# Two halves of a per-sample state read placed in two column groups of TensorE's array

### Which function is being tuned?

```python
# retention, one token:            S = g*S + k^T v ;            o = q S
# mLSTM, one token:                C = f*C + i * k v^T ;        h = (q C) / max(|q.n|, e^-m)
S = S * state_decay + jnp.einsum('bhsd,bhsv->bhdv', kc * k_decay, vc)
o = ... + jnp.einsum('bhtd,bhdv->bhtv', qc, S) * q_decay
ret_o = head_norm(ret_o, ret_gn_w) * jax.nn.silu(rg)     # mean and variance over the 256 of a head
```

### What does the change do?

The matmul of half j of the contraction now writes partitions 32j to 32j+16 of the bank, so that the two halves lie in two column groups of the array, and each accumulates over the 16 samples by itself. Once per head VectorE copies the second half to SBUF, adds the first half to it, frees the bank, and takes the statistics and the normalised values from that sum. The bank's release moves from the normalising operation to the addition, and a new semaphore, `sy_dve`, tells GpSimd that the normalised values are there.

```diff
+    XH = R.new([16, 256], F32)
...
-    x_full = sem("x_full"); x_free = sem("x_free")
+    x_full = sem("x_full"); x_free = sem("x_free"); sy_dve = sem("sy_dve")
...
             for j in range(2):
-                ins = e.matmul(XB[0:16, 0:256], QM[:, j, b, :], SNB[b % 2][:, j, :], start=(b == 0 and j == 0), stop=(b == 15 and j == 1))
+                ins = e.matmul(XB[32 * j:32 * j + 16, 0:256], QM[:, j, b, :], SNB[b % 2][:, j, :], start=(b == 0), stop=(b == 15))
             ins.then_inc(x_full, 1)
...
             if i == 36:
                 v.wait_ge(x_full, 16 * (a + 1))
                 v.wait_ge(ss2_pool, a)
-                v.step(e.bn_stats(BNS[0][0:16, :], XB[0:16, 0:256]))
+                v.step(e.tensor_copy(XH[:], XB[32:48, 0:256]))
+                v.settle()
+                e.tensor_tensor(XH[:], XH[:], XB[0:16, 0:256], ALU.add).then_inc(x_free, 1)
+                v.wait_ge(x_free, a + 1)
+                v.step(e.bn_stats(BNS[0][0:16, :], XH[:]))
                 v.settle()
                 e.bn_aggr(BNA[0][0:16, :], BNS[0][0:16, :]).then_inc(sbn_dve, 1)
             if i == 37:
                 v.wait_ge(ss2_pool, a + 1)
                 v.wait_ge(y2_pool, 8 * a + 8)
-                e.tensor_scalar(YF[0][0:16, :], XB[0:16, 0:256], BNA[0][0:16, 0:1], SC1[0][0:16, 0:1], ALU.subtract, ALU.mult).then_inc(x_free, 1)
+                e.tensor_scalar(YF[0][0:16, :], XH[:], BNA[0][0:16, 0:1], SC1[0][0:16, 0:1], ALU.subtract, ALU.mult).then_inc(sy_dve, 1)
...
             if i == 37:
-                gp.wait_ge(x_free, a + 1)
+                gp.wait_ge(sy_dve, a + 1)
```

### Where does the old version spend its time?

The page is one execution under the profiler, slowest core; times in us unless marked ns, Lnnn a source line. Parts: engine busy times, 40 slices in busy tenths (PEclk is TensorE's granted clock), DMA queues, the critical chain, the costliest instruction groups (busy, mean ns, idle before and its releaser), DMA issues.

```text
span 2389.1 us, 37018 instructions; the slowest of 8 cores (2375.3 to 2389.1 us)
## 1 busy us (share of the span) xinstructions
PE 2220.7 (93%) x13098; PEld 1107.3 (46%) x13098; DVE 899.8 (38%) x1719; ACT 530.2 (22%) x1142; POOL 549.5 (23%) x771
## 2 busy tenths in 40 slices
PE   4889999999999999779889999999999999999994
PEld 1444454444445445334468844444444444444441
DVE  1340043454344444336442283232323232323267
ACT  0001203333345545415342110101010101010111
POOL 2121023454433333222024360000000000000024
PEclk9999999999999999989999999999999999999998
DMA  9457425575566575881443443434343434343402
GB/s 166 73 90 124 71 54 122 148 167 144 143 165 155 125 158 145 161 206 41 91 102 64 84 84 89 79 63 72 69 73 61 81 55 79 61 80 62 71 36 108
DMA packets 121444, 240.17 MB, mean 101 GB/s; under 512 B 11794, under 2 KB 96274, under 8 KB 107154
## 3 DMA queue, kind: packets, MB, share of 16 engines
q0 software_dynamic: 43888, 144.40, 36.5%
q1 hardware_dynamic: 77378, 93.42, 12.9%
HBM read 337.92 MB, written 44.24 MB: 160 GB/s over the span
## 4 chain that ended last, share of the span: by engine, by line
PE 83%; DMA 6%; DVE 5%; issue 3%; POOL 1%; ACT 1%; DVEq 0%; SPq 0%; another core or an unknown queue 0%; ACTq 0%; POOLq 0%
PE d L647 20%; PE d L657 19%; PE d L454 9%; PE d L422 9%; PE d L460 8%; PE d L612 5%; PE d L581 4%; PE sb L483 1%; PE xb L492 1%; DMA arena<-c_id 1%; DMA arena<-st_ret 1%; DMA C_s<-arena 1%; DMA arena<-w_out 1%; DVE arena L920 1%; DVE arena L992 1%
## 5 line engine op out<-in xcount | busy, mean ns | idle before, releaser
L657 PE MATMUL d<-arena 128*128 128x512 bf16 (+1 forms) x2304 | 511.6, 382 | 17.7 <-DVE arena L920 12.0
L647 PE MATMUL d<-arena 128*128 128x512 bf16 (+1 forms) x3072 | 469.3, 309 | 0.0
L657 PEld LDWEIGHTS d<-arena 128*128 128x128 bf16 (+1 forms) x2304 | 219.8, 97 | 308.1 <-issue 54.4
L647 PEld LDWEIGHTS d<-arena 128*128 128x128 bf16 x3072 | 225.4, 97 | 243.2 <-issue 3.2
L454 PE MATMUL d<-arena 128*128 128x512 bf16 (+1 forms) x1152 | 278.1, 389 | 0.0
L422 PE MATMUL d<-arena 128*128 128x512 bf16 x1024 | 240.7, 388 | 39.0 <-DMA arena<-c_id 35.6
L1013 DVE TENSOR_TENSOR arena<-arena,d 128x512 f32<-128x512 f32 (+1 forms) x252 | 172.9, 686 | 266.6 <-PE d L657 266.6
L1228 ACT ACTIVATE arena<-d 128x512 f32<-128x512 f32 (+1 forms) x192 | 82.3, 458 | 835.8 <-PE d L647 795.0
L1000 DVE TENSOR_TENSOR arena<-arena 128x512 bf16<-128x512 f32 (+1 forms) x192 | 132.7, 715 | 346.1 <-ACT arena L1228 345.5
L460 PE MATMUL d<-arena 128*128 128x512 bf16 x1024 | 242.1, 382 | 1.6 <-ACT arena L1100 1.6
L422 PEld LDWEIGHTS d<-arena 128*128 128x128 bf16 x1024 | 101.9, 100 | 149.9 <-issue 48.6
(11 more groups left out here) (198 smaller groups left out, 1913.0 us busy)
## 6 DMA issues: line engine op xcount, KB each, us to landing
arena<-w_in POOLq DMA_DIRECT2D x48, 1024.0 KB, 11.5
arena<-w_ff POOLq DMA_DIRECT2D x64, 512.0 KB, 5.1
arena<-w_ff POOLq DMA_DIRECT2D x32, 1024.0 KB, 8.2
arena<-st_ret SPq DMA_DIRECT2D x64, 256.0 KB, 4.2
retS_s<-arena SPq DMA_DIRECT2D x64, 256.0 KB, 3.1
arena<-st_C SPq DMA_DIRECT2D x64, 256.0 KB, 4.2
C_s<-arena SPq DMA_DIRECT2D x64, 256.0 KB, 3.2
arena<-w_out POOLq DMA_DIRECT2D x16, 512.0 KB, 12.1
```

The costliest lines, as they stand in the source:

```text
L647: ins = e.matmul(DB[g % 3][:, 0:n], W1[ft % 4][:, dt, :], X1T[:, dt, t0:t0 + n], start=(dt == 0), stop=(dt == 15))
L657: ins = e.matmul(DB[g % 3][0:np_, :], HT[:, fl, tt * 128:tt * 128 + np_], W2[cb][:, fl, :], start=(fl == 0), stop=(fl == 7))
```

### How long did it take before?

| what | value |
|---|---|
| time, median of 3 runs | 2401.98 us (2397.88 to 2537.8) |
| the profiled execution: time, span of its slowest core | 2390.61 us, 2389.1 us |
| TensorE matmul busy | 2220.7 us, 93% of the span |
| VectorE, ScalarE, GpSimd busy | 38%, 22%, 23% |
| chain that ended last | TensorE 83%, DMA 6%, VectorE 5% |
| share of line 492 (the read) in that chain | 1% |
| mean granted TensorE clock over the cores | 0.973 to 0.977 |

### Faster or slower?

The edit saved 0.59% of the run time.

The changed kernel takes 2381.42 us at the median of 9 runs, against 2397.88 us for the kernel before in the same comparison. The ratio is 0.9941 with a 95% interval from 0.9920 to 0.9962, so the change saves 14.1 us (2397.88 x 0.0059), between 9.1 and 19.2 us. One run of each kernel was slow (2537.8 and 2563.99 us), and the ratio is that of the means of the other eight, 2396.7 and 2382.6 us, while the medians differ by 16.5 us.

A forecast was written before the change was run, and what follows sets the result against it. The prediction took TensorE to set the pace while the eight heads run. From 2402 us it took 8 us for the read pairs and added 1 us for VectorE: 2395 us, 8 times in 10 between 2385 and 2408.

The forecast's parts named there:

- That TensorE sets the pace in this stage: Between about 375 and 1137 us, while the eight heads run, TensorE holds 83% of the chain that ended last.
- That 0.10 us of a read is a change of array shape, which stays: Of a read pair's 0.32 us to the next dense start, about 0.22 us is streaming and 0.10 us shape change, which stays.
- The rival that the step from one group to the other costs a further change of shape: In the 128 read pairs, column groups don't overlap and each step between them costs 0.10 us: 13 us more, 2415 us.
- That a pair saves only 0.06 us, since the second weight load must come ahead of its matmul: Per read pair, at most one 0.11 us stream saved, less half a stream for the second weight load; 8 us in all.
- the term of 8 us: The saving counted for the 128 read pairs on TensorE, at 0.06 us a pair.
- an estimate of 10 us: Saving on the read pairs if two column tiles gain 1.6 times, in proportion to the skill's 2.38 times for three.
- That the work on VectorE costs about 1 us in all: Copy and add per head, about 1 us with waits; nothing counted for seven heads before idle time, 1 us for the last.
- That a part of the saving would be lost to other engines and to transfers: Not every saved interval reaches the end, as the step also waits for state transfers and other engines; against the full 14 us.

### Why was the prediction too cautious?

The main cause of the measured outcome: the two matmuls of a read stream side by side when they lie in two column groups. A read then holds TensorE 0.21 us instead of 0.32 us. At 0.11 us each, 128 reads give 14 us, and the kernel became 14.1 us faster (interval 9.1 to 19.2). With both halves put back into one column group, and everything else of the change kept, a read took 0.32 us again and the ratio to the kernel before was 0.9993 (0.9960 to 1.0026), on another chip.

**That TensorE sets the pace in this stage: right.** From the first read to the last the mean over the cores of one execution each fell by 13.4 us (754.8 to 741.4). Of about 14 us taken from TensorE nearly all reached the end of the stage. TensorE's idle time there grew little, from 52.9 to 54.0 us in the mean of the cores, and two lines of the list of its waits on the slowest core show the same, first before and then after (what waits, for what, us in total, times, longest us):

```profile
PE sb L568 <- DVE arena L845: 13.8, 2, 11.1
PE tb L523 <- POOL arena L1353: 4.5, 5, 1.3
```

```profile
PE sb L569 <- DVE arena L846: 17.2, 2, 13.9
PE tb L524 <- POOL arena L1358: 5.0, 5, 1.5
```

**That 0.10 us of a read is a change of array shape, which stays: right in size.** Of the 0.21 us that a read still holds TensorE, one stream is 0.11 us, so 0.10 us remain beside it. That they belong to the shape is read from one difference, whether the dense matmul behind the read has 128 or 16 weight columns (0.32 or 0.22 us before); no run changed it alone. The trace shows where they lie: behind a read the weight load of the 128x128 matmul starts 4 ns ahead of that matmul (616.025 and 616.029 us in the kernel after), while within the dense stream a load starts 0.21 us ahead of its matmul. The rival that the step from one group to the other costs a further change of shape, 13 us in all, did not come about: the two matmuls start together.

**That a pair saves only 0.06 us, since the second weight load must come ahead of its matmul: wrong, and this is the step that failed.** The prediction named 0.11 us as the most that a pair could save, 14 us in all, and then took off half a stream for the second weight load. No row stood behind that half. The trace after shows both loads within 0.09 us, as long as one, and both matmuls within 0.28 us, as long as one. A read holds TensorE 0.106 us less (0.318 to 0.212), so the term of 8 us measured 14 us.

This term alone does not explain the whole miss. With 14 us in place of 8 the prediction's sum is 2402 - 14 + 1 = 2389 us, inside its range of 2385 to 2408. The rest, down to 2381.42 us, comes mostly from the starting point: the sum started from 2401.98 us, the median of three runs, and the nine runs of the comparison gave 2397.88 us, 4.1 us less. Another 1 us is the price set for VectorE, and 2.4 us is that the medians lie 16.5 us apart where the means lie 14.1 us apart. That the time fell just below the range is thus in part chance.

The Trainium skill, "TensorE: Matmul & The Clock Gate", "Measured speedup vs the span model", gives the span of packed matmuls as that of one plus about 4 ns for each further tile. The traces agree: one takes 0.276 us, two 0.28 us, and four, in a run with twice the matmuls in four column groups, 0.29 us. The prediction had scaled the 2.38 times that the Trainium skill gives there for three tiles in proportion, to an estimate of 10 us. By the Trainium skill's span model the estimate is 14 us, from 128 times (0.11 less 0.004) us with the stream of 0.11 us from the rows before, and that was the better line to use.

**That the work on VectorE costs about 1 us in all: right in size, as far as it can be seen.** It delays the statistics by about 1.04 us in each head, ahead of an idle stretch that shrinks by about as much (from 2.22 to 1.21 us in one head, from 2.75 to 1.77 us in another). With the copy and the add left out, on another chip, the ratio was 0.9958 (0.9935 to 0.9982) and the reads spanned 746.3 us, no better than the 0.9941 and 741.4 us with them. What is left shows at the end of the heads, where TensorE's wait for the gated result grew from 4.5 to 5.0 us in total.

**That a part of the saving would be lost to other engines and to transfers: wrong within the stage, open beyond it.** In the stage 13.4 us of about 14 us came through. Of one execution each, the mean span of the cores fell by only 10.3 us, since the stretch behind the last read became 2.6 us longer (1251.4 to 1254.0 us), with TensorE idle there for 36.0 instead of 33.2 us. But that stretch differs between the cores of one execution by up to 11 us (1249.0 to 1259.8), and the saving of 14.1 us has an interval from 9.1 to 19.2 us, so whether some 3 us are lost there is not shown.

### What carries over to other kernels?

Two matmuls with few weight columns that follow each other can be given different column groups through the partitions that they write; the pair then costs one stream, here 0.11 us of 256 columns less for each pair, and the sum on VectorE was free here, since that engine had idle time behind it. Price such a change by the distance between the starts of neighbouring instructions, take nothing off a bound without a row that shows the loss, and give the range room for the starting point, which here moved by 4.1 us between three runs and nine. Where the array changes shape around the matmuls, the 0.10 us for that stayed, so it pays to put more work into one stay in the narrow shape: four matmuls in four column groups held TensorE 0.22 us where two held it 0.21 us.

### What did the runs show of the hardware?

Here a matmul of another column group could start ahead of earlier ones. At the end of seven of the eight heads the read follows eight dense matmuls that also have 16 weight columns, and in the kernel after one of its two matmuls starts before the last two of those, 0.64 us ahead of the other, on all eight cores:

```profile
618.52 1.46 PE L455 MATMUL d<-arena 128*16 128x512 bf16 x6
619.61 0.28 PE L493 MATMUL xb<-arena 128*16 128x256 bf16 x1
619.82 0.59 PE L455 MATMUL d<-arena 128*16 128x512 bf16 x2
620.25 0.27 PE L493 MATMUL xb<-arena 128*16 128x256 bf16 x1
620.36 3.72 PE L455 MATMUL d<-arena 128*16 128x512 bf16 x16
```

In the run with twice the matmuls in four column groups three of the four run ahead:

```profile
612.61 1.46 PE L455 MATMUL d<-arena 128*16 128x512 bf16 x6
613.70 0.28 PE L493 MATMUL xb<-arena 128*16 128x256 bf16 x3
613.91 0.59 PE L455 MATMUL d<-arena 128*16 128x512 bf16 x2
614.34 0.27 PE L493 MATMUL xb<-arena 128*16 128x256 bf16 x1
```

With both halves put back into one column group none does:

```profile
613.45 1.89 PE L455 MATMUL d<-arena 128*16 128x512 bf16 x8
615.18 0.38 PE L493 MATMUL xb<-arena 128*16 128x256 bf16 x2
615.40 3.72 PE L455 MATMUL d<-arena 128*16 128x512 bf16 x16
```

That the one which stays in place is the half in the group of the dense matmuls is inferred from these counts; the records don't name the group. The Trainium skill, "TensorE: Matmul & The Clock Gate", "The mechanism", says that matmuls start and end in program order; these starts differ from it, and the measurement decides. The semaphore that only the last matmul of a read raises does not come early for it: at these 56 reads (seven heads, eight cores) the trace has it raised 0.295 us after the start of the later matmul, 0.02 us after that one's modelled end, and 0.94 us after the start of the earlier one. VectorE reads the bank well after both: at one head its copy starts at 788.68 us, and the later matmul of the read before it starts at 786.73 us:

```profile
786.73 0.27 PE L493 MATMUL xb<-arena 128*16 128x256 bf16 x1
```
